# The down product of the experts by column halves, each with its own eviction and store

### What does this kernel compute?

```
def expert_block(args):
    xb, e = args                                    # 128 x 1024 rows, expert number
    hid = jax.nn.silu(xb @ w_gate[e]) * (xb @ w_up[e])      # 128 x 512
    return hid @ w_down[e]                                  # 128 x 1024
```

### What was edited?

TensorE now forms the down product half by half: all of columns 0 to 511 from both down pieces, then all of columns 512 to 1023. The end of the first half is marked by the counter `down_mm`; the counter `piece_mm`, which releases the slots, is raised in the second half. ScalarE evicts and stores each half on its own, the first one waiting for `down_mm`, the second for `piece_mm`. Two evictions and two stores of 256 KB stand where one eviction and one store of 512 KB stood, at the same place in ScalarE's order.

```diff
             def times_down(b, s):
                 pe.wait_ge(S["hT_lo"], b)
-                pe.wait_ge(S["y_out"], b)
-                for j in (4, 5):
-                    pe.wait_ge(S["piece_lo"], b * 6 + (j + 1))
-                    at = slot(s, j)
-                    for x in range(KD // 2):
-                        k = (j - 4) * (KD // 2) + x
-                        for half in range(2):
+                pe.wait_ge(S["y_out"], b * 2)
+                for half in range(2):
+                    dst = y_ps[:, half, :]
+                    for j in (4, 5):
+                        if half == 0:
+                            pe.wait_ge(S["piece_lo"], b * 6 + (j + 1))
+                        at = slot(s, j)
+                        for x in range(KD // 2):
+                            k = (j - 4) * (KD // 2) + x
                             cols = slice(x * D + half * 512, x * D + half * 512 + 512)
-                            dst = y_ps[:, half, :]
                             pe.matmul(dst, hT_hi[:, k, :], hi[:, at, cols], start=k == 0, stop=False)
                             pe.matmul(dst, hT_hi[:, k, :], lo[:, at, cols], start=False, stop=False)
                             mm = pe.matmul(dst, hT_lo[:, k, :], hi[:, at, cols], start=False, stop=k == KD - 1)
-                    mm.then_inc(S["piece_mm"], 1)
+                        if half:
+                            mm.then_inc(S["piece_mm"], 1)
+                    if half == 0:
+                        mm.then_inc(S["down_mm"], 1)
...
                     with act.If(b < count + 1):
-                        act.wait_ge(S["piece_mm"], b * 6 + 6)
-                        act.wait_ge(stored[1 - s], i * 16 + 16)
-                        act.activation(y[:, 1 - s, :], y_ps[:].rearrange("p a n -> p (a n)"), ACT.Copy
-                                       ).then_inc(S["y_out"], 1)
-                        act.wait_ge(S["y_out"], b + 1)
-                        act.dma_start(y_blocks[bass.ds(b - 1, 1)].rearrange("o p d -> p (o d)"), y[:, 1 - s, :]
-                                      ).then_inc(stored[1 - s], 16)
+                        act.wait_ge(stored[1 - s], i * 32 + 32)
+                        for half in range(2):
+                            if half:
+                                act.wait_ge(S["piece_mm"], b * 6 + 6)
+                            else:
+                                act.wait_ge(S["down_mm"], b)
+                            act.activation(y[:, 1 - s, half * 512:half * 512 + 512], y_ps[:, half, :], ACT.Copy
+                                           ).then_inc(S["y_out"], 1)
+                            act.wait_ge(S["y_out"], b * 2 + (half + 1))
+                            act.dma_start(y_blocks[bass.ds(b - 1, 1), :, half * 512:half * 512 + 512
+                                                   ].rearrange("o p d -> p (o d)"),
+                                          y[:, 1 - s, half * 512:half * 512 + 512]).then_inc(stored[1 - s], 16)
```

More of the change, by code:

```diff
@@ L2594, in _ @@
             count = act.value_load(rt["count"][0:1, 0:1], min_val=16, max_val=MAXB)
-            act.sem_inc(S["y_out"], 1)
+            act.sem_inc(S["y_out"], 2)
             for s in range(2):
-                act.sem_inc(stored[s], 16)
+                act.sem_inc(stored[s], 32)
             def rows_out(b):
@@ L2648, in _ @@
                     with act.If(b < count + 1):
-                        act.wait_ge(S["piece_mm"], b * 6 + 6)
-                        act.wait_ge(stored[1 - s], i * 16 + 16)
-                        act.activation(y[:, 1 - s, :], y_ps[:].rearrange("p a n -> p (a n)"), ACT.Copy
-                                       ).then_inc(S["y_out"], 1)
-                        act.wait_ge(S["y_out"], b + 1)
-                        act.dma_start(y_blocks[bass.ds(b - 1, 1)].rearrange("o p d -> p (o d)"), y[:, 1 - s, :]
-                                      ).then_inc(stored[1 - s], 16)
-            act.wait_ge(stored[0], 16 * ((count + 1) // 2) + 16)
-            act.wait_ge(stored[1], 16 * (count // 2) + 16)
+                        act.wait_ge(stored[1 - s], i * 32 + 32)
[10 more added lines that the diff above has]
+                                          y[:, 1 - s, half * 512:half * 512 + 512]).then_inc(stored[1 - s], 16)
+            act.wait_ge(stored[0], 32 * ((count + 1) // 2) + 32)
+            act.wait_ge(stored[1], 32 * (count // 2) + 32)
             act.activation(sg[:, 0:1], c["ones"][:, 0:1], ACT.Copy)
```

### What does the profiler show before the change?

How to read it: one execution, slowest core, us unless ns; L and a number is a source line. 1 busy time by engine, 2 the same in 40 slices (tenths; PEclk the granted TensorE clock), 3 DMA queues, 4 the chain that set the end, 5 groups by cost and what they waited for, 6 DMA issues and landing times. The chain is left out here.

```text
span 1528.8 us, 23060 instructions
## 1 busy us (share of the span) xinstructions
PE 1320.6 (86%) x7753; PEld 1131.2 (74%) x7753; DVE 1070.9 (70%) x1262; ACT 843.1 (55%) x1057; POOL 413.5 (27%) x382
## 2 busy tenths in 40 slices
PE   4999999945999967987995699999999999999930
PEld 4999887845999956745884578888888888888820
DVE  5885787645767647915224588888888888888817
ACT  7572445432656453234221377778778777877712
POOL 5020210015464736912210112111111211111113
PEclk9999999976999986999996699999999999999975
DMA  8274976111222127831113599999999999999727
GB/s 252 72 232 132 303 221 168 46 57 43 53 60 55 27 83 286 319 126 23 51 41 125 195 357 406 412 413 407 412 408 412 413 410 414 400 413 414 317 95 289
DMA packets 149680, 357.85 MB, mean 234 GB/s; under 512 B 41999, under 2 KB 94443, under 8 KB 122475
## 3 DMA queue, kind: packets, MB, share of 16 engines
q1 hardware_dynamic: 131803, 297.12, 51.9%
q0 software_dynamic: 11904, 40.42, 7.9%
q10 hardware_dynamic: 5904, 19.40, 3.1%
HBM read 287.62 MB, written 69.27 MB: 233 GB/s over the span
## 5 line engine op out<-in xcount | busy, mean ns | idle before, releaser
L2667 DVE TENSOR_TENSOR w_lo<-w_down,w_hi 128x2048 fp32r<-128x2048 f32 x66 | 148.4, 2290 | 64.1 <-ACT w_hi L2608 64.1
L2667 DVE TENSOR_TENSOR w_lo<-w_gate,w_hi 128x2048 fp32r<-128x2048 f32 x66 | 150.4, 2289 | 22.9 <-ACT w_hi L2608 22.9
L2499 POOL COPY gather_idx<-slot_token 128x1 int32 (+1 forms) x34 | 26.8, 787 | 476.2 <-PE x_turned L2523 448.8
L2608 ACT ACTIVATE w_hi<-w_gate 128x2048 fp32r<-128x2048 f32 x66 | 126.8, 1923 | 51.8 <-PE up_mm L2535 30.4
L2608 ACT ACTIVATE w_hi<-w_up 128x2048 fp32r<-128x2048 f32 x66 | 126.7, 1923 | 49.8 <-PE down_mm L2561 49.8
L2667 DVE TENSOR_TENSOR w_lo<-w_up,w_hi 128x2048 fp32r<-128x2048 f32 x66 | 150.7, 2287 | 4.2 <-ACT w_hi L2608 0.2
L2608 ACT ACTIVATE w_hi<-w_down 128x2048 fp32r<-128x2048 f32 x66 | 123.4, 1914 | 43.9 <-issue 21.3
L2559 PE MATMUL down_mm<-w_hi,hidden_T_hi 128*128 128x512 f32 x264 | 106.8, 404 | 8.9 <-DVE hidden_T_lo L2702 8.9
L2533 PE MATMUL gate_mm<-w_hi,gathered_T_hi 128*128 128x512 f32 x264 | 106.8, 405 | 7.9 <-DVE gathered_T_lo L2672 7.7
L2533 PE MATMUL up_mm<-w_hi,gathered_T_hi 128*128 128x512 f32 x264 | 105.9, 401 | 0.0
L2535 PE MATMUL gate_mm<-w_hi,gathered_T_lo 128*128 128x512 f32 x264 | 104.7, 397 | 0.0
(11 more groups left out here) (434 smaller groups left out, 3374.7 us busy)
## 6 DMA issues: line engine op xcount, KB each, us to landing
w_down<-in_expert_w_down SPq DMA_DIRECT2D x66, 1024.0 KB, 7.2
w_gate<-in_expert_w_gate SPq DMA_DIRECT2D x64, 1024.0 KB, 7.5
w_up<-in_expert_w_up SPq DMA_DIRECT2D x64, 1024.0 KB, 8.3
expert_rows_dram<-expert_out ACTq DMA_DIRECT2D x33, 512.0 KB, 8.5
expert_rows_dram<-ones SPq DMA_DIRECT2D x32, 512.0 KB, 6.2
s_rows<-s_rows_dram SPq DMA_DIRECT2D x9, 1184.0 KB, 7.6
x<-s_rows_dram SPq DMA_DIRECT2D x7, 1184.0 KB, 6.1
w_raw<-in_w_in SPq DMA_DIRECT2D x12, 512.0 KB, 5.9
```

What stands on the lines that cost most here:

```text
L2608: act.activation(hi[:, slot(s, j), :], flat(j), ACT.Copy).then_inc(S["piece_hi"], 1)
L2667: dve.tensor_tensor(lo[:, at, :], flat(j), hi[:, at, :].bitcast(F32), ALU.subtract).then_inc(S["piece_lo"], 1)
```

### What were the times without the change?

| | |
|---|---|
| time, median of 3 runs | 1528.6 us (1526.36 to 1532.08) |
| the profiled execution: its own time, and the span of its trace | 1530.52 us, 1528.8 us |
| busy share of the span | PE 86%, PEld 74%, DVE 70%, ACT 55%, POOL 27% |
| stores of expert blocks (`expert_rows_dram<-expert_out`) | 33 of 512 KB, median 8.5 us to landing |
| from 940 to 1000 us, inside the expert loop: busy of 60 us | PE 60.00, DVE 51.83, ACT 47.63; granted clock 1.00; 411 GB/s |
| evictions of the down product (L2651), 900 to 1460 us | mean 1010 ns |
| silu over 128x512 on ScalarE (L2612), 900 to 1460 us | mean 579 ns |

### What did the forecast say?

ScalarE's and VectorE's weight splits, feeding TensorE just in time, were taken as the bound. Splits about 1.6 us later cost about 0.7 us a block, 22 us over 32 blocks, less about 1 us at the end: 1550 us, 1537 to 1570.

### Did it help?

The edit cost 1.1% of the run time.

The kernel after the change takes 1546.24 us (median of 4 runs, 1545.11 to 1548.22) against 1529.57 us before (4 runs): 16.7 us more, a ratio of 1.0111 with a 95% interval of 1.0092 to 1.0130. The profiled execution took 1548.22 us, with a span of 1546.5 us.

What follows compares the result with a forecast made beforehand.

Steps and rivals of the forecast that it cites:

- VectorE's idle time is no slack: Expert loop: VectorE idles 1.92 us before the first down split, but its later rows are ready only 0.18 us before the gate product.
- The later release of piece 4: Down product: slot released after 18 matmuls instead of 12, 1.36 us later; 0.79 us falls into ScalarE's wait, 0.57 us left.
- The first half's early end gains nothing: ScalarE's order: the first half's eviction stands behind the next up split, so ending early gains nothing.
- The second eviction and store: ScalarE: two evictions of about 0.58 us replace one of 1.01 us, 0.15 us more; second store's gap about 0.92 us.
- Half of the delay for each block: Chain from a down product to the gate product two blocks on: a 1.6 us delay costs about half for each block.
- the discount on every second block: Expert loop: slack left at the shorter gap of every second block lowers the cost to about 0.7 us a block.
- The end: Last block, with no splits in the way of its earlier store: gives back about 1 us.
- The rival, slack that absorbs the second store: Second store issues in other work's shadow, VectorE's chain has more slack: 1527.5 us; chance 0.08 for same, 0.04 for faster.
- A second rival, the smaller packets of a saturated DMA: From the follow-up runs, not the prediction: twice as many half-size store packets slow the DMA engines, about 17 us; no chance given.

### Why was the prediction right, and where its sum was off?

**What made the kernel slower.** The main cause is the second eviction and store on ScalarE, which lie on the chain from one block's down product, through ScalarE's down splits and VectorE, to the gate product two blocks on; the later release of the slots by the new order of the matmuls is the smaller part. With two evictions and two stores alone, in the old order of the down product, the kernel took 1540.98 us against 1530.12 us (ratio 1.0064, 1.0046 to 1.0082); with the new order alone and one eviction and one store it took 1533.92 us (ratio 1.0026, 1.0014 to 1.0039). The whole change has a ratio of 1.0111. In the traces, from the loop's first turned rows to the last down matmul, the second eviction and store alone add 11.4 us, the new order alone 5.9 us, and the whole change 18.3 us. With the change whole but its stores issued by SyncE, it took 1524.01 us against 1530.02 us before, so the cost goes when the issues leave ScalarE: the down splits then start 8.98 us after the down product, earlier than the 9.97 us of before, which leaves room for the later release too.

**VectorE's idle time is no slack: right in the turn that counts, but read from a row of the other turn.** The prediction took the 1.92 us that VectorE waits for the down splits for no slack, because the low half of the turned rows was ready at 1205.89, only 0.18 us before TensorE's gate product. But that row belongs to the turn before, in which VectorE waits 1.46 us for the down splits and then once more on the way (first row); the rows behind the 1.92 us are the other two. From the kernel before:

```profile
1201.86 2.29 DVE L2667 TENSOR_TENSOR w_lo<-w_gate,w_hi 128x2048 fp32r<-128x2048 f32 x1 [0.42 <-ACT w_hi L2608]
...
1217.45 4.55 DVE L2667 TENSOR_TENSOR w_lo<-w_gate,w_hi 128x2048 fp32r<-128x2048 f32 x2
...
1222.52 1.22 DVE L2672 TENSOR_TENSOR gathered_T_lo<-x_turned,gathered_T_hi 128x1024 fp32r<-128x1024 f32 x1
```

Behind the wait of 1.92 us VectorE has no gap, and the rows are ready at 1223.74, again 0.18 us before the gate product (1223.92). The 0.18 us themselves measure no slack: they stand in both turns, though VectorE waits 0.42 us on the way in one of them. They also stand with the change whole and its stores issued by SyncE, where VectorE waits 0.33 and 0.43 us for the two gate splits; ScalarE's second gate split waits 0.81 us there for TensorE's own up product. In the longer turn about 0.1 us was left, by an estimate from two rows: the low halves of the gate pieces took 4.55 us and take 4.48 us after the change, and a gate product that waits for its rows starts 0.14 us behind them (1235.29 to 1235.43) in place of 0.18 us. After the change VectorE still waits 2.30 us for the down splits, and TensorE's gate product waits for the rows.

**The later release of piece 4: right, a little too large.** Piece 4 is the first of the two down pieces, and its slot, which the next up split needs, now comes free after 18 of the 24 matmuls in place of 12. I took 0.57 us for it; from the start of the down product to the first eviction it is 8.02 us after against 7.58 us before, 0.44 us. With the new order alone the down splits start 0.45 us later. The two up splits overlap by 0.1 us when they run back to back, which the sum left out.

**The first half's early end gains nothing: right in the loop.** Its eviction stands behind the up splits in ScalarE's order and starts at 1218.95, when the second half has ended too (the next gate product starts at 1216.60).

**The second eviction and store: right in kind, the term that was mis-sized.** I added 0.15 us for the evictions and a whole second gap of 0.92 us, together 1.07 us; measured are 0.78 us (3.17 against 2.39 us from the first eviction to the down splits). Between the two evictions lie only 0.61 us, of which the issue itself takes 0.34 us. The 0.92 and 1.38 us behind the last store hold more than the issue, which takes 0.34 us in either: they go with the way to the next turn, which is not paid twice. ScalarE's loop writes out two turns, and the idle time is 0.92 us between the two, 1.38 us at the end of a pair and about 1.7 us where an outer loop over six pairs turns as well. What the way takes by itself no run separates. So the delay was 1.22 us a turn in place of 1.6 us, which put the forecast at 1550 us, above the 1546.24 us measured.

**Half of the delay for each block: right; the discount on every second block: not borne out.** As the chain reaches two blocks on, I took half of the delay for each block. After the change a pair of blocks takes 36.91 us against 35.73 us, 1.18 us more for a delay of 1.22 us in each turn, so 0.59 us a block. I had also taken off 0.1 us a block for the shorter gap of every second block. In the traces the turn with the longer gap alone sets the pair, and the shorter gap of the other turn only makes idle time elsewhere. So the discount was in the main luck: it made up for a part of the term that was too large, and without it the forecast would have been some 3 us higher.

After the change the longer turn's down product starts at 1210.93, its down splits at 1222.12, the gate product at 1235.43 and the next down product of the same parity at 1247.76: 11.19 us to the splits and 25.64 us from there on. With the same 25.64 us the other kernels' pairs come out too, unless TensorE's own work, 35.7 us, is longer:

| kernel | down product to down splits, longer turn | plus 25.64 | a pair, mean of 12 |
|---|---|---|---|
| before | 9.97 us | 35.61 us | 35.73 us |
| halves of the row in smaller pieces, one store | 10.19 us | 35.83 us | 35.90 us |
| new order alone | 10.42 us | 36.06 us | 36.13 us |
| second eviction and store alone | 10.69 us | 36.33 us | 36.39 us |
| the change | 11.19 us | 36.83 us | 36.91 us |
| the change, stores issued by SyncE | 8.98 us | 34.62 us | 35.69 us |

In the four rows from the smaller pieces to the change the mean lies 0.06 to 0.08 us above the sum. Two of the twelve longer turns, those that end six pairs, take about 0.34 us more (11.53 us in the change), which is 0.06 us of it. The turn with the shorter gap would by the same sum give 36.39 us after the change (10.75 us and 25.64 us), and so sets nothing.

**The end: right, half as large.** The last block has no splits in the way of its first store. The part behind the last down matmul is 0.50 us shorter, where I had 1 us.

**The rival, slack that absorbs the second store, fell**: only about 0.1 us a pair was there. It shows as the difference of the sums: the release alone adds 0.40 us a pair, the second eviction and store alone 0.66 us, both 1.18 us, since each alone first uses up that slack.

**A second rival, the smaller packets of a saturated DMA, is no more than a small part.** The DMA share is 1.01 in the loop before and after, so it was worth a test. From 900 to 1440 us no wait for a load of weights stands in the list of waits, before or after. With the packets halved in one store the kernel took 1533.45 us against 1530.12 us (ratio 1.0024, 1.0010 to 1.0037), and the issue on ScalarE grew from 0.34 to 0.55 us, which alone delays the down splits by 0.21 us. With as many packets as the change, issued by SyncE, the slowdown is gone: with the same 66 stores the kernel took 1546.24 us from ScalarE's queue and 1524.01 us from SyncE's. The Trainium skill, in "Trainium Kernel Development and Optimization", section Key Constraints, says that DMAs issued from different engines run on the same 16 DMA engines, and that issuing from several "only saves the sequencer's issue time". The runs agree as far as the DMA goes, whose share from 1000 to 1060 us was 1.01 with the issues on ScalarE and 1.02 with them on SyncE; but more was saved than the issue time. The down splits came 2.21 us earlier (8.98 against 11.19 us), and the two issues are 0.68 us of that; the wait for the end of each eviction and the idle time behind the last issue went with them, as they had stood in ScalarE's order. The Trainium skill, in "Perfetto Trace Analysis", section What "DMA-bound" means, says that a DMA's slice in an issuing engine's track is the making of descriptors and no movement of data; the trace agrees, with 0.55 us for 256 pieces and 0.34 us for 128 of the same 512 KB.

### What carries over to other kernels?

Before a transfer is split to start it earlier, look at what stands ahead of it in the order of the engine that issues it: an early signal is worth nothing behind work that waits for a later one, while every further issue is paid in that engine's time (here 0.78 us a turn with its eviction). Idle time of an engine is slack only if the end of what follows it has slack; follow it to the next instruction of the engine that has no gaps. A small time between data and its reader is no measure of that slack either (here 0.18 us, with and without waits ahead of it); look for waits on the way. Issues that an engine off the path could make cost nothing here, but only at a place in its order where the data is ready: one turn too early, the kernel with the same stores took 1774.56 us.

### What did the runs show of the hardware that I had not expected?

The time of an issue on ScalarE's queue went with the number of pieces, not with the bytes: 0.34 us for 128 pieces of 4 KB, 0.34 us for 128 of 2 KB, 0.55 us for 256 of 2 KB.

With the stores issued by SyncE one turn too early, so that ScalarE waited for the down weights, TensorE had gaps of about 5.5 us a turn (116.5 us in the 21 turns from 900 to 1440 us) and its granted clock fell. Its timeline and its window, the window with PE, PEld, DVE, ACT and POOL busy, granted clock, DMA share and GB/s:

```profile
1201.38 0.79 PE L2572 MATMUL down_mm<-w_hi,hidden_T_hi 128*128 128x512 f32 x1 [5.42 <-DVE hidden_T_lo L2719]
```

```profile
1000.00:1060.00 60.00, 49.17 (x204) 40.25 (x204) 37.48 (x23) 32.95 (x26) 8.95 (x4) 0.87 0.64 257
```

The 0.87 is a mean of TensorE's two clock levels. Behind the gap shown, from 1201.40 to 1203.40, the granted clock was 0.50, the lower level (1.2 GHz), and the down matmuls behind the first took 0.63 us each against 0.39 us in the kernel before, at 1.00, the higher level (2.4 GHz). With the gaps of the change, about 1 us in 60, the clock stayed at 1.00.
